# Three projections computed as stationary weight tiles between other products, and a new order of the panels

## The diff under test

c, h and b (six panels, now all whole) are no longer products of their own. Each is cut into 16 tiles of 128 x 128, which are stationary while xo's 68 token columns move, so the result comes out by feature and needs no turn. One such guest tile follows each of the 96 split matmuls of eight host panels (qm, all of gy, half of gm). xo is scaled ahead by the tokens' norm ("own factors"). Both halves of gy are split now. v1 comes between, km and vm come after the hosts, and the attention units sit in km, vm and ga; raw4, raw5, raw6, raw7 and raw9 join the panel buffers in other places of the list. LAG is 6. The first up pair is interleaved in two halves around the turn of x2's second half, with eight tiles of the second pair between them; the sum of squares and the row factors use score banks, and `low_last` puts VectorE's half of a split behind the product in wm1 and wo. The diff, cut to its core:

```diff
-LAG = 4
...
+GUESTS = ("c", "h", "b")
+GUEST_PANELS = [(kind, i) for kind in GUESTS for i in range(2)]
+HOSTS = [("qm", 0), ("qm", 1), ("gy", 0), ("gy", 1), ("gy", 2), ("gy", 3), ("gm", 0), ("gm", 1)]
+HOSTED, TILES = 12, 16
+
 
 def whole(panel):
 
-    return panel[0] == "up" and panel[1] % 2 == 0 or panel in (("gy", 0), ("gy", 1), ("c", 0), ("c", 1))
+    return panel[0] == "up" and panel[1] % 2 == 0 or panel[0] in GUESTS
 
 
 def plan():
 
-    panels = [(kind, i) for kind in ("k", "qi", "q", "v", "qm", "gy", "km", "vm", "c", "h", "b") for i in range(2)]
-    panels += [("gy", 2), ("gy", 3)] + [(kind, i) for kind in ("ga", "gm") for i in range(4)]
-    panels += [(kind, i) for i in range(2) for kind in ("wa", "wy", "wm")] + [("wo", i) for i in range(4)]
+    panels = [("k", 0), ("k", 1), ("qi", 0), ("qi", 1), ("q", 0), ("q", 1), ("v", 0), ("c", 0), ("qm", 0), ("c", 1), ("qm", 1),
+              ("v", 1), ("gy", 0), ("h", 0), ("gy", 1), ("h", 1), ("gy", 2), ("b", 0), ("gy", 3), ("gm", 0), ("b", 1),
+              ("gm", 1), ("km", 0), ("km", 1), ("vm", 0), ("vm", 1)]
+    panels += [("ga", i) for i in range(4)] + [("gm", 2), ("gm", 3)]
+    panels += [("wa", 0), ("wa", 1), ("wy", 0), ("wm", 0), ("wy", 1), ("wm", 1)] + [("wo", i) for i in range(4)]
     for j in range(FT // 2):
         panels += [("up", 2 * j), ("up", 2 * j + 1)] + [("down", j - LAG)] * (j >= LAG)
     panels += [("down", d) for d in range(FT // 2 - LAG, len(DOWN))]
 
-    at_unit = [("vm", 1), ("c", 0), ("c", 1), ("h", 0), ("h", 1), ("b", 0), ("b", 1), ("gy", 2), ("gy", 3), ("ga", 0)]
+    at_unit = [("km", 0, 1), ("km", 1, 0), ("km", 1, 1), ("vm", 0, 0), ("vm", 0, 1), ("vm", 1, 0), ("vm", 1, 1), ("ga", 0),
+               ("ga", 1), ("ga", 2)]
+    guests_read = {("gy", 0): "c", ("gy", 3): "h", ("gm", 1): "b"}
+    main = [p for p in panels if p[0] not in GUESTS]
     steps, agenda = [], []
 
     def add(*s):
@@ -96,6 +106,15 @@
             add(entry[1])
             agenda.remove(entry)
 
+    def unit(at):
+        if at in at_unit:
+            u = at_unit.index(at)
+            add(("score", u))
+            later(1, ("exp", u))
+            later(2, ("normalise", u))
+            later(3, ("turn", ("p", u)))
+            later(4, ("av", u))
+
...
+        if (kind, i) == ("up", 1):
             add(("turn", ("x2", 1)))
...
             add(("copy factors",))
-        if p + N_SPLIT - 1 < len(panels) and not whole(panels[p + N_SPLIT - 1]):
-            add(("split", p + N_SPLIT - 1), ("split low", p + N_SPLIT - 1))
+        low_last = []
+        if p + N_SPLIT - 1 < len(main) and not whole(main[p + N_SPLIT - 1]):
+            ahead = panels.index(main[p + N_SPLIT - 1])
+            add(("split", ahead))
+            low_last = [("split low", ahead)]
+            if not ((kind, i) == ("wm", 1) or kind == "wo"):
+                add(*low_last)
+                low_last = []
         if kind == "up" and i % 2 == 1 and i > 1:
             add(("silu", i // 2 - 1))
...
+                for _ in range(2 if kind == "v" else 1):
...
                 later(1, ("key factors",))
+                later(2, ("own factors",))
...
                 chain((kind,))
-            if (kind, i) == ("h", 1):
-                later(1, ("turn", ("u",)))
-                later(2, ("short conv",))
-            if (kind, i) == ("b", 1):
-                later(1, ("turn", ("b",)), ("short conv low",))
         elif kind[0] == "g":
             product("product", (kind, i // 2), i % 2)
             if kind == "gy" and i < 2:
-                add(rounds.pop(0))
+                add(("features", 5 + 2 * i), ("features", 6 + 2 * i))
+            add(*rounds[:1])
+            del rounds[:1]
         elif kind in ("wa", "wm", "wy"):
             product("product", (kind, i), 0)
             if kind == "wm":
...
+            add(*low_last)
         elif kind == "wo":
             product("product", ("wo", i % 2), i // 2)
+            add(*low_last)
...
             product("product", ("up", i // 2), i % 2)
-            if i == 0:
+            if i == 1:
                 add(("sum of squares",))
-            if i == 1:
+            if i == 2:
                 add(("row factors",))
...
+        if (kind, i) in guests_read:
+            add(("guest read", guests_read[kind, i]))
+            if (kind, i) == ("gy", 3):
+                add(("short conv",))
+            if (kind, i) == ("gm", 1):
+                add(("short conv low",))
+        unit((kind, i))
...
+    main = [p for p in panels if p[0] not in GUESTS]
+    at = {p: sum(TB if q[0] in ("k", "v") else MB if q[0] in ("km", "vm") else 1 for q in main[:n])
+          for n, p in enumerate(main)}
+    place, free_at = [], [0] * N_RAW + [at[p] for p in (("gy", 0), ("ga", 0), ("gm", 3), ("wa", 1), ("wo", 1), ("ga", 0))]
     for n, p in enumerate(panels):
         place.append(free_at.index(min(free_at)))
-        free_at[place[n]] = at[p] + 1 if whole(p) else at[panels[max(n - 2, 0)]] + (n + 1) / 1000
+        if p[0] in GUESTS:
+            free_at[place[n]] = at[HOSTS[(TILES * GUEST_PANELS.index(p) + TILES - 1) // HOSTED]] + 1
+        else:
+            free_at[place[n]] = at[p] + 1 if whole(p) else at[main[max(main.index(p) - 2, 0)]] + (n + 1) / 1000
...
@@ -992,19 +1013,36 @@
                         dve.scalar_tensor_tensor(lo[:, k, :], feat[:, k, :], col(g0 + k), hi[:, k, :], ALU.mult,
                                                  ALU.subtract).then_inc(feat_lo, 1)
                     if g == 4:
-                        dve.tensor_tensor(xo[:, :, :], row_feat[:, :, :],
-                                          cst[:, G0:G0 + KD].unsqueeze(2).to_broadcast([P, KD, R]), ALU.mult)\
-                           .then_inc(xo_done, 1)
+                        link(dve.tensor_tensor(xo[:, :, :], row_feat[:, :, :],
+                                               cst[:, G0:G0 + KD].unsqueeze(2).to_broadcast([P, KD, R]), ALU.mult))
                 elif kind == "copy factors":
                     dve.wait_ge(n_rstd, TB)
                     dve.tensor_copy(factors[:, :, :], n_stats[:, 2, 0:TB].unsqueeze(2).to_broadcast([P, TB, ID + IH]))\
                        .then_inc(factors_done, 1)
                     dve.wait_ge(n_rstd, TB + 1)
                     dve.tensor_scalar(f_stats[:, 6:7], rstd(TB), 0.5, None, ALU.mult).then_inc(gate_scale_done, 1)
+                    dve.wait_ge(pool_const, 2)
+                    dve.tensor_scalar(own_diag[:, :], ident[0:R, 0:R], rstd(TB), None, ALU.mult).then_inc(own_diag_done, 1)
+                elif kind == "own factors":
+                    n = turn_of[step]
+                    dve.wait_ge(turn_ready, n + 1)
+                    dve.tensor_tensor(xo[:, :, :], xo[:, :, :], t_bank[n % 2][:, 0:R].unsqueeze(1).to_broadcast([P, KD, R]),
+                                      ALU.mult).then_inc(turn_read["dve"], 1)
+                    wait_turn_read(dve, n)
+                    dve.sem_inc(xo_done, 1)
+                elif step == ("guest read", "h"):
+                    dve.wait_ge(guest_ready, 4)
+                    dve.wait_ge(c_read, 1)
+                    dve.tensor_tensor(ubuf[:, :, HALO:HALO + R], four(guest_bank["h"][:, 0:4 * R], R), c_feat[:, :, :],
+                                      ALU.mult).then_inc(h_read, 1)
+                elif step == ("guest read", "b"):
+                    dve.wait_ge(guest_ready, 6)
+                    dve.tensor_tensor(cv[:, 1, :], cv[:, 0, :], guest_bank["b"][:, 0:4 * R], ALU.mult).then_inc(b_read, 1)
                 elif kind == "short conv":
 
-                    dve.wait_ge(u_turned, 1)
-                    wait_turn_read(dve, turn_of["u",])
+                    dve.wait_ge(h_read, 1)
+                    dve.tensor_copy(ubuf[:, :, 0:HALO], ubuf[:, :, HALO + OWN:HALO + R]).then_inc(u_done, 1)
+                    dve.wait_ge(u_done, 1)
                     tap = lambda t: cst[:, tap_a(t, 0):tap_a(t, 0) + 4].unsqueeze(2).to_broadcast([P, 4, R])
                     acc, tmp = four(cv[:, 0, :], R), four(cv[:, 1, :], R)
...
+                p = panel_at[of, half]
+                if g == 0:
+                    pe.wait_ge(xo_done, 1)
+                    wait_bank_read(pe, KEYS - 1)
+                if g == 2 * TILES:
+                    pe.wait_ge(s_read["act"], IH)
+                if g == 4 * TILES:
+                    pe.wait_ge(c_read, 1)
+                if g % TILES == 0:
+                    pe.wait_ge(raw_landed[place[p]], 16 * filled[p])
+                at = (2 * half + c) * R
+                tile = pe.matmul(guest_bank[of][:, at:at + R], whole_panel(p)[:, k, c * P:(c + 1) * P], xo[:, k, :],
+                                 start=k == 0, stop=k == KD - 1)
+                if g % TILES == TILES - 1:
+                    tile.then_inc(guest_ready, 1)
+
+            def own_rows_hosting(ps, a, p, part, host):
+
+                w = split_panel(p)
                 for k in range(4):
```

(152 more changed lines are left out.)

75 lines of the change are left out of this document (25 added, 50 removed).

## The computation

```python
xn = rmsnorm(x, g_mix)
proj = xn @ w_in
(b_a, c_a, h_a, q, k, v, qi, ki, wi, qm, gate_logits) = split(proj)

y_a = (b_a * causal_dwconv(c_a * h_a, conv_a_w)) @ w_a_out      # c_a, h_a, b_a: 512 columns each
y_b = dsa_attention(rmsnorm(q), rmsnorm(k), v, qi, ki, wi) @ w_b_out   # top-128 keys by the indexer, 8 heads
km, vm = split(rmsnorm(mem, g_mem) @ w_mem_kv)                  # 256 memory tokens, 4 heads
y_m = memory_attention(rmsnorm(qm), rmsnorm(km), vm) @ w_m_out
g = sigmoid(gate_logits)                                        # three gates of 1024 columns: ga, gy, gm
x = x + (g[0] * y_a + g[1] * y_b + g[2] * y_m) @ w_o

gate, val = split(causal_dwconv(rmsnorm(x, g_ffn) @ w_up, conv_f_w))   # 2 x 2816 columns
out = x + (silu(gate) * val) @ w_down
```

## Baseline

| | |
|---|---|
| median of 3 runs | 324.05 us (323.15 to 324.66) |
| profiled execution: span of the slowest core | 325.2 us (cores 317.5 to 325.2) |
| TensorE matmuls (PE) | 293.9 us busy, 90% |
| TensorE weight loads (PEld) | 231.8 us, 71% |
| VectorE (DVE) | 262.9 us, 81% |
| ScalarE (ACT) | 193.0 us, 59% |
| DMA | 85.30 MB, mean 262 GB/s |

### Profiler output for the unedited kernel

The page is one execution under the profiler, slowest core; times in us unless marked ns, Lnnn a source line. Parts: engine busy times, 40 slices in busy tenths (PEclk is TensorE's granted clock), DMA queues, the critical chain, the costliest instruction groups (busy, mean ns, idle before and its releaser), DMA issues.

```text
span 325.2 us, 5266 instructions; the slowest of 8 cores (317.5 to 325.2 us)
## 1 busy us (share of the span) xinstructions
PE 293.9 (90%) x1970; PEld 231.8 (71%) x1970; DVE 262.9 (81%) x475; ACT 193.0 (59%) x322; POOL 28.9 (9%) x38
## 2 busy tenths in 40 slices
PE   0459999899999989999999999889999999999944
PEld 0459995699848985355566755557999899999822
DVE  0555697986599999898987889994378999999984
ACT  0667896972385247476589687644255466667621
POOL 2001664060010110000000000000000000000001
PEclk9969999999999999999999999999699999999995
DMA  6999999880159923999598999999968999999401
GB/s 110 255 286 336 308 347 327 286 303 2 25 192 289 317 84 124 332 329 337 199 363 269 301 322 340 320 319 353 340 243 312 313 327 321 344 344 338 196 2 33
DMA packets 13273, 85.30 MB, mean 262 GB/s; under 512 B 1532, under 2 KB 1660, under 8 KB 3904
## 3 DMA queue, kind: packets, MB, share of 16 engines
q1 hardware_dynamic: 12760, 83.83, 78.0%
q0 software_dynamic: 272, 1.05, 1.0%
q10 hardware_dynamic: 216, 0.09, 0.2%
HBM read 84.70 MB, written 0.26 MB: 261 GB/s over the span
## 4 chain that ended last, share of the span: by engine, by line
PE 40%; DVE 38%; DMA 8%; issue 5%; ACT 4%; SPq 4%; ACTq 0%; DVEq 0%
DVE wlo L1040 20%; PE bank L1181 10%; PE bank L1183 9%; PE bank L1182 9%; DMA x<-x_rows 8%; DVE taps L1145 3%; DVE conv L1154 3%; PE bank L1415 2%; ACT whi L839 2%; PE bank L1221 2%; PE bank L1200 2%; DVE work L1082 2%; PE bank L1436 2%; DVE taps L1140 1%; PE bank L1228 1%
## 5 line engine op out<-in xcount | busy, mean ns | idle before, releaser
L1040 DVE TENSOR_TENSOR wlo<-raw,whi 128x1024 fp32r<-128x1024 f32 (+2 forms) x119 | 136.6, 1189 | 19.6 <-ACT whi L839 19.1
L839 ACT ACTIVATE whi<-raw 128x1024 fp32r<-128x1024 f32 (+2 forms) x120 | 116.4, 1022 | 8.6 <-DMA raw<-panel 5.0
L1228 PE MATMUL bank<-x_t,raw 128*128 128x66 f32 x352 | 55.2, 255 | 1.2 <-DVE x_t L967 0.6
L1228 PEld LDWEIGHTS bank<-x_t,raw 128*128 128x128 f32 x352 | 52.4, 194 | 1.7 <-issue 0.8
L1181 PE MATMUL bank<-whi,xn_hi 128*128 128x256 f32 x128 | 38.1, 297 | 16.0 <-DVE wlo L1031 12.4
L1181 PEld LDWEIGHTS bank<-whi,xn_hi 128*128 128x128 f32 x128 | 25.9, 202 | 16.5 <-issue 12.4
L1182 PE MATMUL bank<-whi,xn_lo 128*128 128x256 f32 x128 | 37.6, 293 | 0.0
L1183 PE MATMUL bank<-wlo,xn_hi 128*128 128x256 f32 x128 | 37.5, 293 | 0.0
L1181 PE MATMUL bank<-whi,xo_hi 128*68 128x512 f32 (+2 forms) x96 | 36.1, 380 | 0.0
L1182 PE MATMUL bank<-whi,xo_lo 128*68 128x512 f32 (+2 forms) x96 | 34.9, 367 | 0.0
L1183 PE MATMUL bank<-wlo,xo_hi 128*68 128x512 f32 (+2 forms) x96 | 34.9, 366 | 0.0
(11 more groups left out here) (210 smaller groups left out, 549.1 us busy)
## 6 DMA issues: line engine op xcount, KB each, us to landing
raw<-panel SPq DMA_DIRECT2D x71, 1024.0 KB, 9.9
raw<-panel SPq DMA_DIRECT2D x4, 512.0 KB, 13.0
x_tok<-x SPq DMA_DIRECT2D x4, 512.0 KB, 18.5
raw<-panel SPq DMA_DIRECT2D x2, 592.0 KB, 21.4
x_feat<-x_features SPq DMA_DIRECT2D x1, 1024.0 KB, 16.6
mem_feat<-mem_features SPq DMA_DIRECT2D x1, 1024.0 KB, 18.9
mem_tok<-mem POOLq DMA_DIRECT2D x1, 1024.0 KB, 11.1
x_feat<-x_features SPq DMA_DIRECT2D x2, 256.0 KB, 8.4
```

Of the source, the lines that this page charges most:

```text
L839: act.activation(whi[split_at[p] % N_SPLIT][:, sl], raw[place[p]][:, sl], ACT.Copy)\
L1040: dve.tensor_tensor(wlo[at][:, sl], raw[place[p]][:, sl], whi[at][:, sl], ALU.subtract)\
L1228: return pe.matmul(ps[:, c * UPR:(c + 1) * UPR], w[:, k, c * P:(c + 1) * P], x2_t[:, k, :], start=start, stop=stop)
```

## Timing with the edit

Slower: a run takes 5.4% more time than it did.

The changed kernel took 342.7 us (340.96 to 344.72) against 324.2 us. The ratio on record is 1.054 times the time before, interval 1.044 to 1.064, which is 17.5 us; the two medians are 18.5 us apart. It is slower, outside the predicted range and on the other side. In some executions the cores of one die show a lower granted clock and run longer; such times and cores are left out of the comparisons, and core 2 of a kernel is compared with core 2 of the kernel before. Times of an experiment in us are its ratio times 324.2.

The account below looks back on a forecast made before the run. It took TensorE to bound the stretch computing c, h and b, and summed -6 + 1.5 - 1 + 0.5 = -5 us to 319 us, range 312 to 325.5, with 0.71 for faster by over 0.5%.

Parts of the forecast that it names:

- TensorE bounds the stretch in which c, h and b are computed, so matmul time taken out there moves the end.: From 147 to 190 us TensorE never idles; 20 us of matmuls removed, 15 us added, so it gains 5 to 6 us.
- two panels fewer in hand, 1 to 2 us: From 190 to 223 us, raw5 and raw9 come free only when ga begins; 1 to 2 us of the gain lost.
- My warning: From 190 us the saturated DMA queue starts two 1.05 MB panels short, 6.4 us; about 327 us; slower at all had 0.16.
- A guest adds 0.155 us, 15 us in all.: In c, h and b as 96 guest tiles: 0.155 us each, estimated from a 0.14 us spacing in the interleaved up product.
- 20 us removed: TensorE work saved by c, h and b and by splitting the first gy product: 18.2 + 1.7 us, besides two turns.
- The early part stays as it was.: Ahead of the hosts: the forecast sum has no term for this part, and scaling xo was put at nothing.
- Down panels six pairs behind instead of four cost 0 to 2 us either way.: From 262 to 314 us VectorE is busy 51.28 of 52 us; the longer lag only puts its splits in a later place.
- Interleaving the first up pair around x2's turn gains 1 us.: At x2's turn, interleaving the first up pair should give about 1 us.

## Afterwards

### Why the prediction was wrong

The forecast was 319 us; the change takes 342.7 us, 1.054 times the time before. The main cause is in two parts; the execution is divided at the last gate product. From the key factors' matmuls (at about 43 us) to it, 9.1 us are lost because unread guest panels (the panels of c, h and b) hold the panel buffers: ScalarE's waits for panels grew from 3.3 to 34.7 us on core 2, and when the guests' buffers were given on at landing and the buffers dealt out by that, with every panel still loaded and every matmul still made, they fell to 8.1 us and the stretch from 154.2 to 143.2 us. The loss reaches TensorE through VectorE, whose steps behind a late split come late too: one wait of TensorE for such a step grew from 1.1 to 5.8 us on core 2. From the last gate to the last output 9.3 us are added, of which the longer lag is 4.4 to 4.7: with it alone in the kernel before, the time rose by 1.0%, and with it alone taken back in the changed kernel, the stretch fell from 135.1 to 130.4 us. With both undone the kernel took 1.007 times the time before.

- **TensorE bounds the stretch in which c, h and b are computed, so matmul time taken out there moves the end.** This step failed. It held for the old order, where TensorE never idled from 147 to 190 us. The new order makes the buffers the bound: a host product with its guests takes 12 x 0.4 = 4.8 us, and panels come through one buffer every 8.4 us. I had counted buffers only at the start of the gates (two panels fewer in hand, 1 to 2 us) and not walked the list of places through the hosts (the split products that guest tiles follow), where four gy panels in a row share raw2. That could be read off the code before any run. My warning, a DMA queue short of bytes after 190 us, was the wrong mechanism: DMA was at a share of 0.5 while the engines waited. With the first the trace agrees: while VectorE still had gy0 in raw2, from 72 to 79 us, the queue moved 2 GB/s, and from 80 to 86 us 341 GB/s; it was 172 GB/s from 84 to 97 us against 324 GB/s from 113 to 133.
- **A guest adds 0.155 us, 15 us in all.** Nearly right. On the timeline of the slowest core after:

```profile
113.04 0.33 PE L1267 MATMUL bank<-xo,raw 128*128 128x68 f32 x2
113.18 0.42 PE L1278 MATMUL bank<-whi,xo_hi 128*68 128x512 f32 x1
113.44 0.33 PE L1267 MATMUL bank<-xo,raw 128*128 128x68 f32 x2
```

  A host and its guest take 0.40 us; the host alone took 0.23, so a guest adds 0.17, 16 us for 96. Against 20 us removed that is a gain of 4, not 5 to 6. I had taken 0.14 us from the spacing of a tile and the matmul behind it in the up product, but the tile delays the next start as well. Core 7 before:

```profile
270.32 0.34 PE L1228 MATMUL bank<-x_t,raw 128*128 128x66 f32 x2
270.91 0.28 PE L1247 MATMUL bank<-wlo,xo_hi 128*66 128x256 f32 x1
271.03 0.33 PE L1228 MATMUL bank<-x_t,raw 128*128 128x66 f32 x2
```

  Two tiles and two matmuls take 0.59 us, a matmul alone 0.12, so a tile adds 0.17 to 0.18 us there too. Nothing of the gain reached the end even with the waits gone: the kernel with both losses undone was 2.1 us longer by the two stretches (142.2 + 130.8 against 145.1 + 125.8).
- **The early part stays as it was.** I had put the scaling of xo at nothing. VectorE does it in 0.72 us ahead of the indexer's work, TensorE's idle time before the next turn grew from 1.37 to 2.01 us on core 2, and its clock fell to half for a while (last section). From the key factors to the first v block read it takes 24.1 us instead of 21.6 there, and 22.5 to 25.9 on the cores of all kernels with the change. That eats about 2.5 of the 4 us.
- **Down panels six pairs behind instead of four cost 0 to 2 us either way.** Wrong in size: 4.4 to 4.7 us slower. I took VectorE's work as a sum that may lie anywhere. But in a pair without a down panel VectorE waits for ScalarE, so a pair gets 0.6 to 0.8 us shorter, not 2.4, when its down panel leaves, while at the end each panel costs its full length.
- **Interleaving the first up pair around x2's turn gains 1 us.** It gained nothing that can be seen. From x2's second half to the last output core 2 took 94.9 us before and 95.3 in the changed kernel with the lag of four: 0.4 us more. No run took the interleaving alone.
- **What is left** of the loss behind the last gate, 4 to 5 us, lies mostly ahead of x2: on core 2 it takes 34.5 us from the last gate to x2's second half instead of 31.2. It is probably work that moved: the last two memory units of attention end 9 us ahead of the last gate in the old order (179.3 against 188.0 us on core 2) and 4 us behind it in the new one (197.6 against 193.2). No kernel tested this alone, so it stays open.

### What to carry to other kernels

Before a panel is loaded ahead and kept whole, write down for each buffer what passes through it and when its reader lets go, and compare a buffer's round (here 4.9 us to land and 3.5 us to split) with the time in which the matmuls eat a panel; a queue at half load beside engines that wait for it is the sign. Work that fills another engine's waiting time is worth more where it is than its busy time says, so a delay that moves it to the end of the kernel costs its full length there. When a stage is known to be bound by one engine, check that it still is after the change, and not only how much of that engine's work has gone.

### What the runs showed of the hardware

A short idle time of TensorE can cost more than its length. On core 2 before, 1.37 us of idle time ahead of a turn left the granted clock at 1.00; after, 2.01 us in the same place were followed by 0.62 on average from 57 to 61 us, so partly the lower level of 1.2 GHz:

```profile
57.00:61.00 4.00, 3.56 (x29) 3.52 (x30) 3.94 (x7) 4.00 (x6) 0.00 (x0) 1.00 0.90 309
```
```profile
57.00:61.00 4.00, 3.19 (x14) 3.10 (x15) 3.89 (x6) 3.64 (x5) 0.00 (x0) 0.62 0.70 220
```

In the same four microseconds TensorE made 29 matmuls before and 14 after; matmuls of one shape start 0.21 us apart there, and 0.12 us apart once the clock is full again. It does not happen each time. On all 22 cores of the kernel before and of its two variants that idled 1.36 us here, the clock of the next 4 us was 1.00; of the 38 cores that idled 2.0 us in the changed kernel and its variants, it was 0.57 to 0.68 on 25 and 1.00 on 13. What decides between them no run shows. "TensorE: Matmul & The Clock Gate" of the Trainium skill, in "Part 1: The HAM clock gate", says that the clock passes half of its pulses when the engine has been idle and all of them when it has been busy; the rows agree with the two levels, and on these 25 cores the fall came after 2 us of idle time. A longer wait does the same: TensorE idled 5.8 us ahead of qm's turn, and the clock averaged 0.79 from 97 to 113 us on core 2.

With two panel buffers left empty while v, qm and the first gy panels are loaded, the kernel before lost only 0.6 to 0.9 us between the key factors and the last gate product, though ScalarE's panel waits rose from 3.3 to 5.9 us. A buffer that stands empty is not a cost by itself. In the changed kernel four panels in a row shared one buffer, beside products that eat a panel in half the time, and that cost 9 to 11 us.
